# Five edits in one long transformer kernel: setup's sum of squares, the order of the parts of pair 1, a weight split, the first rotated query, and an output projection that is begun earlier

## The chip, the cores and the metric

The kernel runs on one core of a Trainium2 chip. A core has five engines that work side by side, each with its own list of instructions: TensorE (PE, matrix products, with its weight loads shown apart as PEld), VectorE (DVE), ScalarE (ACT), GpSimd (POOL) and SyncE (SP, which issues the transfers). They meet only at semaphores. The metric is device microseconds from start to end of one execution, as the median of three runs; lower is better.

## The reference, cut to what matters

The program computes two stacks of two layers each. The first two layers, in which all five edits lie, are:

```
h = concat([meta_tokens, x])                          # 16 + 512 = 528 rows of 1024
u = rms_norm(h, norm_pre[0])                          # edit A: the sum of squares of this norm
y = [u, u_prev - u] @ [[w_in], [mu * w_in]]           # r, k, v, g: 2048 columns each, and two low-rank parts
w, a = decay and gate from the low-rank parts         # edit B: the start of the 16 pairs of heads
for t: S = S * w_t + (S a_t) b_t^T + v_t k_t^T;  y_t = S r_t          # 32 heads of 64
h += rms_norm((group_norm(y) + bonus) * silu(g) @ w_out, norm_post[0])   # edit C: w_out's first weights
u = rms_norm(h, norm_pre[1])
c_q, c_kv, k_rope, g = split(u @ w_in)                # latent attention, 16 heads
q = rms_norm(c_q) @ w_q_up;  q_rope = rope(q[64:])    # edit D: the order of these in head 0
k, v = rms_norm(c_kv) @ w_kv_up
o = causal softmax(q k^T + q_rope k_rope^T) @ v
h += rms_norm((o * silu(g)) @ w_out, norm_post[1])    # edit E: begun inside head 15
```

All of it is in 32-bit floats. A second stack (a convolution and Fourier mixer, then grouped attention) follows and is not touched.

## The kernel before, in words

Activations lie transposed: 1024 features as KD = 8 blocks of 128 partitions, 528 rows along the free side, which TensorE takes in two halves of 264. Weights come through a ring of four slots of 128x1024, which SyncE fills in the order of the stream. Large projections are made from rounded parts: an operand is split into a high and a low part, and `split_products` (L1320 to L1322) adds high times high, high times low and low times high, so an output tile of KI = 16 row blocks costs 96 products (16 blocks, 3 parts, 2 halves).

There is no scheduler around the five places: each engine's program is written by hand and the order of its instructions is the order of the code. They follow one another so:

**Setup.** ScalarE squares the eight blocks of x (`act_norm`, L193). TensorE sums over partitions by multiplying each square with a matrix of ones (`pe_norm`, L207), ScalarE takes the root (L197).

**16 pairs of heads.** One loop on each engine; pair 0 is unrolled. Pair 0 projects straight from 32-bit operands. For the pairs after it the mixed input is split into parts once, 24 tiles of 128x528 in all: ScalarE rounds each (L488, the low buffer), VectorE subtracts (L498), ScalarE copies the high part (L492). VectorE does its share after the last form of pair 0 (`dve_pair`, L535 to L555). A pair's weights are rounded by ScalarE (`act_weights`, L439) and split by GpSimd (L564).

**18 passes of the state scan.** Straight code. ScalarE copies m_rows and later a_rows out of PSUM; VectorE makes the norm's and the gate's last steps (L1110, L1112).

**The first output projection.** `pool_c` splits its first two weight loads (`pool_split`, L1341 and L1344) and then the tail of the gated rows (L1754, L1760).

**Latent attention.** `pe_up` makes a head's key, raw rotated part, query and rotated part (L1952, and L1974 for the product with the rotation matrix); VectorE adds the rotation up (L1998). `pe_head` makes scores (L2017), turns the probabilities (L2045) and multiplies with the values (L2061); `act_head` takes exponentials (L1986), `dve_head` divides (L2115) and gates, `pool_head` copies the next values (L2153, L2155) and splits the gated rows of a finished head (L1760, L1764). Four heads are a turn; the last turn is unrolled.

**The second output projection.** `pe_project_mixer` calls `pe_tiles`: 8 output tiles in a loop of turns, each waiting for its bank of PSUM (`wide[0]` to `wide[3]`), its weights and the gated rows. ScalarE empties each tile (`act_project_mixer`).

Of the kernel before, what the change touches and what calls it, by code (L numbers as in the profile page):

```python
# [22 lines left out]
F32 = mybir.dt.float32  # L23
# [5 lines left out]
P = 128  # L29
# [116 lines left out]
def program(nc, x_in, stream, lora_in, par_in, con_in, dft_in, out, forms, mixed):  # L146


    with ExitStack() as ctx:
# [24 lines left out]
        const_set, eps_set = sem("const_set"), sem("eps_set")  # L174
# [25 lines left out]
        def pe_norm(pe, st, kt, width, sq, ps):  # L200
            w = ps(width)
            parts = [(w[:, b, :], slice(b * HALF, (b + 1) * HALF)) for b in range(2)] if width == L else [(w, slice(0, width))]
            for k in range(kt):
                st.sq += 1
                pe.wait_ge(sq_made, st.sq)
                for dst, cols in parts:
                    mm = pe.matmul(dst, ones, sq(k)[:, cols], start=k == 0, stop=k == kt - 1)  # L207
# [92 lines left out]
        def act_setup(act):  # L300
            act.wait_ge(eps_set, 2)
            act_norm(act, norm["act"], lambda k: x_t[:, k, :], KD, L, lambda k: mixed_in[:, 0, k, :], wide_ps(0), 0, D)
# [13 lines left out]
        def dve_setup(dve):  # L316
            dve.memset(epsilon[:, 0:1], RMS_EPS).then_inc(eps_set, 1)
            dve.memset(epsilon[:, 1:2], GN_EPS).then_inc(eps_set, 1)
# [122 lines left out]
        def act_pair(act, i, first, last=False):  # L441
# [9 lines left out]
            if not first:  # L451
# [41 lines left out]

        def dve_in_parts(dve):
            for n in range(SPLIT * KD):
# [4 lines left out]
        def dve_pair(dve, i, first):  # L500
# [42 lines left out]
            step(dve.tensor_tensor(a_inv[:, PAD:], a_kk[:, PAD:], a_a[:, PAD:], ALU.mult))  # L543
            after(12)
# [684 lines left out]
        def pe_tiles(pe, load, count, kt, rhs, width, loop=True, after=None, ready=None, split=None, order=None, credit=None, bank=0, begun=0):  # L1229
# [8 lines left out]
            def tile(j, t, n):  # L1238
# [3 lines left out]
                for i, k in enumerate(order or range(kt)):  # L1242
# [11 lines left out]
                    for b in range(2 if width == L else 1):  # L1254
                        dst = wide[(bank + t) % SLOTS][:, b, 0:HALF if width == L else width]
# [126 lines left out]

        splits_made = [SPLIT * (PAIRS - 1)]
# [100 lines left out]
        def act_project_mixer(act, load, m, gain, u_parts, width, parts, begin, regular, prelude=None):  # L1484
# [9 lines left out]
            for n in range(KD):  # L1494
                t = n % (SLOTS // 2)
                if n + 1 < KD:
# [5 lines left out]
                act_square(act, tile_ps(t, L), t % 2, n, L)  # L1502
                act.activation(halves(m[:, n, :], L), tile_ps(t, L), ACT.Copy).then_inc(tile_left, 1)
# [242 lines left out]
        def pool_c(pool):  # L1746
            pool.wait_ge(q["a_rows"], GROUPS * PAIRS)
# [195 lines left out]
        def pe_up(pe, H, x, j, first=False):  # L1943
# [21 lines left out]
            mm.then_inc(e["made"] if x % 2 == 0 else ring.done(k_load), 1)  # L1965
            if x % 2 == 0:
# [10 lines left out]
        def act_up(act, x, j, what):  # L1977
# [1033 lines left out]
```

## Time and profile before

| | before |
|---|---|
| median of 3 runs | 2309.0 us |
| the runs | 2307.81, 2309.0, 2319.52 us |
| the profiled execution, its own time | 2319.26 us |
| its span | 2317.5 us |
| mean granted TensorE clock | 0.97 |
| busy: TensorE, VectorE, GpSimd, ScalarE | 92%, 53%, 41%, 38% |

The busy shares are means over stages with very different limits. What an engine waits for at one place is read from the timeline of that place: a row gives the start, the length, the engine, the line, what is written from what, and in square brackets how long the engine had been idle and which instruction released it.

### The profile page before, as it was taken

What the parts mean: (1) busy time and instruction counts of PE and PEld (TensorE: products, weight loads), DVE (VectorE), ACT (ScalarE), POOL (GpSimd) and SP (SyncE); (2) the same over time, 40 slices, a digit from 0 to 9 for tenths busy, and PEclk for the clock granted to TensorE, in tenths of its full rate; (3) what the DMA queues carried; (4) which work ended last, traced back from release to release, by engine and by line L of the source; (5) the groups of instructions that cost most, each with busy time, mean ns of one, the idle gap of its engine ahead of it and who ended that gap; (6) DMA issues with size and microseconds to landing.
All of it is one profiled execution on the core that took longest, in us unless ns stands there. A gap on an engine that the chain in (4) does not pass through costs nothing.

```text
span 2317.5 us, 57546 instructions
## 1 busy us (share of the span) xinstructions
PE 2139.4 (92%) x23340; PEld 1806.1 (78%) x23340; DVE 1230.5 (53%) x1976; ACT 875.4 (38%) x2220; POOL 949.1 (41%) x609
## 2 busy tenths in 40 slices
PE   6799999997999999997989999999989899998997
PEld 4688998886888888886889966777779677776775
DVE  6755565564566666665126613554420566428674
ACT  1644444443655555554432122333322201202351
POOL 1133333333323323325535821222164498456355
PEclk8999999999999999997999999999989999999999
DMA  2234444447333433432322220101112332222102
GB/s 95 93 118 155 150 162 151 150 139 166 80 69 75 95 82 61 95 69 93 112 73 75 90 73 28 37 18 36 37 47 90 116 96 64 66 80 64 46 1 72
DMA packets 158981, 197.92 MB, mean 85 GB/s; under 512 B 121040, under 2 KB 123344, under 8 KB 156496
## 3 DMA queue, kind: packets, MB, share of 16 engines
q1 hardware_dynamic: 158800, 195.25, 28.3%
q8 instruction: 145, 2.38, 0.4%
q14 instruction: 36, 0.29, 0.0%
HBM read 156.24 MB, written 38.99 MB: 84 GB/s over the span
## 4 chain that ended last, share of the span: by engine, by line
PE 60%; issue 6%; DVE 5%; POOL 3%; ACT 2%; DVEq 0%; POOLq 0%; ACTq 0%
PE wide L833 10%; PE wide L1320 9%; PE wide L1321 9%; PE wide L1322 9%; PE wide L1952 5%; PE wide L2061 3%; PE wide L1840 2%; PE wide L2017 1%; PE wide L2637 1%; PE wide L2045 1%; PE wide L858 1%; PE wide L2317 1%; PE wide L2620 1%; POOL x_w L1130 1%; PE wide L2021 1%
## 5 line engine op out<-in xcount | busy, mean ns | idle before, releaser
L1320 PE MATMUL wide<-mixed_high,w_high_rwkv_in 128*128 128x264 f32 x720 | 211.1, 293 | 16.4 <-issue 9.3
L1322 PE MATMUL wide<-mixed_high,w_low_rwkv_in 128*128 128x264 f32 x720 | 206.8, 287 | 0.0
L564 POOL TENSOR_TENSOR w_low_rwkv_in<-weights,w_high_rwkv_in 128x1024 fp32r<-128x1024 f32 x45 | 107.7, 2409 | 175.6 <-ACT w_high_rwkv_in L439 175.6
L1130 POOL TENSOR_TENSOR x_w<-n,masks 128x192 f32<-128x192 f32 x48 | 28.8, 600 | 360.2 <-ACT n L1003 360.2
L355 PE MATMUL wide<-mixed_in,weights 128*128 128x264 f32 x672 | 161.0, 398 | 12.3 <-DVE mixed_in L325 12.3
L355 PEld LDWEIGHTS wide<-mixed_in,weights 128*128 128x128 f32 x672 | 127.9, 194 | 45.1 <-issue 16.2
L1320 PEld LDWEIGHTS wide<-mixed_high,w_high_rwkv_in 128*128 128x128 f32 x720 | 138.2, 192 | 29.1 <-issue 27.2
L1341 POOL TENSOR_TENSOR w_high<-weights,con 128x1024 fp32r<-128x1024 f32 x45 | 108.8, 2417 | 73.0 <-PE wide L1322 47.5
L1322 PEld LDWEIGHTS wide<-mixed_high,w_low_rwkv_in 128*128 128x128 f32 x720 | 138.2, 192 | 0.0
L833 PE MATMUL wide<-x_w,n_levels 64*64 64x64 f32 x2752 | 120.8, 223 | 4.3 <-DVE b_and_k L1067 0.3
L1067 DVE TENSOR_TENSOR b_and_k<-wide,b_k_masks 128x384 f32<-128x384 f32 (+1 forms) x160 | 75.4, 513 | 84.7 <-PE wide L891 84.7
L833 PE MATMUL wide<-e,x_w 64*64 64x64 f32 x2752 | 119.8, 219 | 0.1
L1344 POOL TENSOR_TENSOR w_low<-weights,w_high 128x1024 fp32r<-128x1024 f32 x45 | 118.4, 2632 | 3.5
L1952 PE MATMUL wide<-latents,weights 128*128 128x264 f32 x512 | 116.6, 386 | 0.9 <-ACT v_rows L1871 0.9
L1124 POOL TENSOR_TENSOR n_levels<-n,masks 128x192 f32<-128x192 f32 (+1 forms) x96 | 113.8, 1205 | 0.0
L833 PE MATMUL wide<-x_w,e 64*64 64x64 f32 x2176 | 101.7, 221 | 10.8 <-ACT e L1015 9.2
L1952 PEld LDWEIGHTS wide<-latents,weights 128*128 128x128 f32 x512 | 96.2, 190 | 17.3 <-issue 1.7
L833 PEld LDWEIGHTS wide<-x_w,n_levels 64*64 64x64 f32 x2752 | 99.0, 134 | 13.1 <-ACT x_w L1008 4.1
L1082 DVE TENSOR_TENSOR x_w<-wide,x_w 128x384 f32<-128x384 f32 (+1 forms) x176 | 92.0, 540 | 28.3 <-PE wide L833 22.6
L2153 POOL COPY v_now<-v_rows 16x128 f32 (+1 forms) x16 | 4.5, 281 | 247.6 <-PE wide L2061 203.4
L833 PEld LDWEIGHTS wide<-e,x_w 64*64 64x64 f32 x2752 | 100.7, 135 | 2.0 <-ACT e L1015 0.3
L1320 PE MATMUL wide<-u_high_mla,w_high_mla 128*128 128x264 f32 x336 | 96.4, 287 | 0.9 <-ACT inv_rms L1421 0.9
(397 smaller groups left out, 6407.1 us busy)
## 6 DMA issues: line engine op xcount, KB each, us to landing
weights<-in_stream SPq DMA_DIRECT2D x200, 512.0 KB, 3.6
forms<-form SPq DMA_DIRECT2D x16, 2020.5 KB, 6.3
forms_in<-forms SPq DMA_DIRECT2D x96, 144.0 KB, 4.5
forms_in<-forms SPq DMA_DIRECT2D x32, 288.0 KB, 4.5
gate_bonus<-forms SPq DMA_DIRECT2D x16, 576.0 KB, 4.0
r_ahat_r<-forms SPq DMA_DIRECT2D x32, 144.0 KB, 3.4
mixed<-gate_bonus SPq DMA_DIRECT2D x14, 264.0 KB, 2.1
gated<-mixed SPq DMA_DIRECT2D x14, 264.0 KB, 4.8
```

The source lines that it names most:

```text
L355: mm = pe.matmul(dst[:, b, 0:HALF], ring.slot(load)[:, k * P:(k + 1) * P], rhs[:, k, b * HALF:(b + 1) * HALF], start=k == 0, stop=k == kt - 1)
L564: pool.tensor_tensor(w_in[1][:, at, :], ring.slot(load), w_in[0][:, at, :].bitcast(F32), ALU.subtract).then_inc(w_split, 1)
L833: mm = pe.matmul(out[rows], lhsT[rows], rhs[rows], start=start, stop=stop)
L1067: dve.tensor_tensor(b_k[:, par_, hd, chunks[0]:chunks[-1] + 1, :, :].rearrange("p c s n -> p c (s n)"), b_k_bank(arg, hd)[:, 0:n * width]. ...
L1082: dve.tensor_tensor(both, inv_bank[g][:, 0:2 * n].rearrange("p (s n) -> p s n", s=2)[:, :, 0:m], both, ALU.add).then_inc(q["xw_added"], 1)
L1124: return pool.tensor_tensor(n_lvl[:, first:last, grp(g), :], n_all[:, grp(g), :].unsqueeze(1).to_broadcast([P, n, GC, C]), b_con[:, 1 + fi ...
L1320: pe.matmul(dst, w[0], x[0], start=start, stop=False)
L1321: pe.matmul(dst, w[0], x[1], start=False, stop=False)
L1322: return pe.matmul(dst, w[1], x[0], start=False, stop=stop)
L1341: pool.tensor_tensor(w_hi[:, load % 2, :].rearrange("p (k n) -> p k n", k=KD), ring.slot(load).rearrange("p (k n) -> p k n", k=KD), ones.u ...
L1344: pool.tensor_tensor(w_lo[:, load % 2, :], ring.slot(load), w_hi[:, load % 2, :].bitcast(F32), ALU.subtract).then_inc(w_split, 1)
L1952: mm = pe.matmul(dst[:, b, 0:HALF], w[:, k * P:(k + 1) * P], latents[:, k0 + k, b * HALF:(b + 1) * HALF], start=k == 0, stop=k == kt - 1)
```

## The change

Five edits, all in the order or the place of work; no transfer is added or taken away.

A. Setup: VectorE adds squares 1 to 6 onto square 0 (into `diff[:, 0]`, unused there); TensorE multiplies the ones matrix with square 7 and with that sum only.

B. Pair 1: the first three of VectorE's 24 subtractions go into pair 0, behind `kk_inv`; ScalarE's rounding of pair 1's second weights goes among the 24 tiles.

C. GpSimd's split of the first output projection's two first loads waits for m_rows and no longer for a_rows.

D. Head 0: the product with the rotation matrix is made before the query's eight products, into another bank.

E. Head 15: behind its scores TensorE makes seven of 16 row blocks of the second output projection's first tile (into `wide[3]`; the head's own values go to `wide[1]`). GpSimd splits that projection's two first loads behind the last copy of values, before the splits of heads 12 to 15. The projection's tiles are straight code.

```diff
         def pe_norm(pe, st, kt, width, sq, ps):
...
+            pe.wait_ge(sq_made, kt)
+            for dst, cols in parts:
+                pe.matmul(dst, ones, sq(kt - 1)[:, cols], start=True, stop=False)
+            pe.wait_ge(eps_or_x_added, EPS + kt - 2)
+            for dst, cols in parts:
+                mm = pe.matmul(dst, ones, diff[:, 0, cols], start=False, stop=True)
             mm.then_inc(n_summed, 1)
...
         def dve_setup(dve):
...
+            for k in range(1, KD - 1):
+                dve.wait_ge(sq_made, k + 1)
+                if k > 1:
+                    dve.wait_ge(eps_or_x_added, EPS + k - 1)
+                dve.tensor_tensor(diff[:, 0, :], mixed_in[:, 0, 0, :] if k == 1 else diff[:, 0, :], mixed_in[:, 0, k, :], ALU.add).then_inc(eps_or_x_added, 1)
...
             for n in range(n_tiles + 2):
+                if n == 2 * KD + 2:
+                    act_weights(act, 1, 2)
...
+        IN_AHEAD = 3
+
         def dve_in_parts(dve):
+            dve_in_low(dve, range(IN_AHEAD, SPLIT * KD))
+
+        def dve_in_low(dve, tiles):
+            for n in tiles:
                 j, k = divmod(n, KD)
                 dve.wait_ge(s["in_rounded"], n + 1)
...
             step(dve.tensor_tensor(a_inv[:, PAD:], a_kk[:, PAD:], a_a[:, PAD:], ALU.mult))
+            if first:
+                dve_in_low(dve, range(IN_AHEAD))
...
+        def pool_split_now(pool, load, parts):
+            hi, lo = parts
+            ring.wait_full(pool, load)
+            pool.tensor_tensor(hi.rearrange("p (k n) -> p k n", k=KD), ring.slot(load).rearrange("p (k n) -> p k n", k=KD),
+                               ones.unsqueeze(1).to_broadcast([P, KD, P]), ALU.mult).then_inc(w_high, 1)
+            splits_made[0] += 1
+            pool.wait_ge(w_high, splits_made[0])
+            pool.tensor_tensor(lo, ring.slot(load), hi.bitcast(F32), ALU.subtract).then_inc(w_split, 1)
...
         def pool_c(pool):
-            pool.wait_ge(q["a_rows"], GROUPS * PAIRS)
+            pool.wait_ge(q["m_rows"], GROUPS * PAIRS)
             pool_split(pool, (FIRST["rwkv_out"], 2), w_rwkv)
...
+            if first:
+                ring.wait_full(pe, q_load, j)
+                pe.wait_ge(e["evac"], 1)
+                for b in range(2):
+                    mm = pe.matmul(wide[1][:, b, 0:HALF], mcon("rot_mla", P), q_rope_raw[:, b * HALF:(b + 1) * HALF], start=True, stop=True)
+                mm.then_inc(e["made"], 1)
+                product(wide[2], wq, 0, Q_TILES).then_inc(e["made"], 1)
+                return
...
             else:
+                pe_out_begin(pe, H)
                 pe.wait_ge(e["pt"], 6 * H + 6)
+            pv = wide[1] if ends else wide[3]
...
+        OUT_BEGUN = 7
+
+        def pe_out_begin(pe, H):
+            load = FIRST["mla_out"]
+            pe.wait_ge(e["gated"], 2 * H + 2)
+            pe.wait_ge(w_split, seen["pe"].splits + 1)
+            for k in range(OUT_BEGUN):
+                pe.wait_ge(y_split, STORED + k + 1)
+                cols = slice(k * P, (k + 1) * P)
+                for b in range(2):
+                    split_products(pe, wide[3][:, b, 0:HALF], [w[:, load % 2, cols] for w in w_out], gated_parts(k, b), k == 0, False)
...
             if last and x == 3:
-                pool_split(pool, (FIRST["mla_out"], 2), w_out)
                 pool_split_head(pool, H, y_low)
                 return
-            pool.wait_ge(e["pv"], H + 2)
             if last and x == 2:
+                ring.wait_used(pool, of_pair(3)[0], j)
                 for k in range(H - 2, H + 1):
                     pool_split_head(pool, k, y_low)
                 return
+            pool.wait_ge(e["pv"], H + 2)
             pool_v(pool, H + 2, x % 2)
+            if last and x == 1:
+                for load in range(FIRST["mla_out"], FIRST["mla_out"] + 2):
+                    pool_split_now(pool, load, [w[:, load % 2, :] for w in w_out])
...
-            pe_project_mixer(pe, FIRST["mla_out"], gated_parts, split=w_out, ready=lambda i: pe.wait_ge(y_split, STORED + i + 1))
+            pe_project_mixer(pe, FIRST["mla_out"], gated_parts, split=w_out, ready=lambda i: pe.wait_ge(y_split, STORED + i + 1),
+                             loop=False, begun=OUT_BEGUN, first_bank=3)
...
-            with act.Fori(1, PAIRS - 1) as i:
+            act_pair(act, 1, False, weights=False)
+            with act.Fori(2, PAIRS - 1) as i:
                 act_pair(act, i, False)
```

The order of the instructions at three places follows. The first is VectorE's program at the end of pair 0 (`low_k` is the low buffer of the first eight tiles of the input), before:

```order
L543 TENSOR_TENSOR kk_inv<-kk,a 128x528
L545 TENSOR_TENSOR form<-kk_inv,p_inv 128x528
L551 TENSOR_TENSOR form<-wide,form 128x264
L551 TENSOR_TENSOR form<-wide,form 64x264 x2
L555 SCALAR_TENSOR_TENSOR form<-tanh_g,wide 128x528
L498 TENSOR_TENSOR low_k<-mixed_in,low_k 128x528 x8
L498 TENSOR_TENSOR low_r<-mixed_in,low_r 128x528 x8
```

and VectorE's program at the same place after:

```order
L557 TENSOR_TENSOR kk_inv<-kk,a 128x528
L512 TENSOR_TENSOR low_k<-mixed_in,low_k 128x528 x3
L561 TENSOR_TENSOR form<-kk_inv,p_inv 128x528
L567 TENSOR_TENSOR form<-wide,form 128x264
L567 TENSOR_TENSOR form<-wide,form 64x264 x2
L571 SCALAR_TENSOR_TENSOR form<-tanh_g,wide 128x528
L512 TENSOR_TENSOR low_k<-mixed_in,low_k 128x528 x5
L512 TENSOR_TENSOR low_r<-mixed_in,low_r 128x528 x8
```

Three of the eight subtractions of `low_k` now stand ahead of the last five instructions that make the forms. The second place is TensorE's program at head 0 (`wide<-latents,weights` are the up-projections, `mla_tables` holds the rotation matrix), before:

```order
L1840 MATMUL wide<-weights,latents 128x512 x8
L1952 MATMUL wide<-latents,weights 128x264 x20
L1974 MATMUL wide<-squares_or_out,mla_tables 128x264 x2
L2186 UNCONDITIONAL_BRANCH
L2186 ISA
L2006 ISA
L2017 MATMUL wide<-squares_or_out 128x264 x2
```

and TensorE's program there after:

```order
L1867 MATMUL wide<-weights,latents 128x512 x8
L1979 MATMUL wide<-latents,weights 128x264 x12
L1997 MATMUL wide<-squares_or_out,mla_tables 128x264 x2
L1979 MATMUL wide<-latents,weights 128x264 x8
L2240 UNCONDITIONAL_BRANCH
L2240 ISA
L2041 ISA
L2052 MATMUL wide<-squares_or_out 128x264 x2
```

The two rotation products have moved ahead of the query's eight. The third place is GpSimd's program in the last heads (`v_now` are copies of values, `y_low_mla_last` and `y_high_mla` the split of a head's gated rows, the `w_` names the split of a weight load), before:

```order
L2155 COPY v_now<-v_rows 128x512
L1760 TENSOR_TENSOR y_low_mla_last<-gated,con 128x528
L1764 TENSOR_TENSOR y_low_mla_last<-gated,y_low_mla_last 128x528
L1760 TENSOR_TENSOR y_high_mla<-gated,con 128x528
...
L1341 TENSOR_TENSOR w_high_mla_out<-weights,con 128x1024
L1344 TENSOR_TENSOR w_low_mla_out<-weights,w_high_mla_out 128x1024
```

and GpSimd's program there after:

```order
L2205 COPY v_now<-v_rows 128x512
L1403 TENSOR_TENSOR w_high_mla_out<-weights,con 128x1024
L1407 TENSOR_TENSOR w_low_mla_out<-weights,w_high_mla_out 128x1024
L1403 TENSOR_TENSOR w_high_mla_out<-weights,con 128x1024
L1407 TENSOR_TENSOR w_low_mla_out<-weights,w_high_mla_out 128x1024
L1787 TENSOR_TENSOR y_low_mla_last<-gated,con 128x528
L1791 TENSOR_TENSOR y_low_mla_last<-gated,y_low_mla_last 128x528
L1787 TENSOR_TENSOR y_high_mla<-gated,con 128x528
```

The four weight instructions have moved from behind the splits of heads 12, 13 and 14 (nine instructions) to a place ahead of them.

## Rows read from the trace of the kernel before

**Rows 1.** The page: busy time, share of the span and instructions of each engine.

```profile
PE 2139.4 (92%) x23340; PEld 1806.1 (78%) x23340; DVE 1230.5 (53%) x1976; ACT 875.4 (38%) x2220; POOL 949.1 (41%) x609
```

**Rows 2.** Timeline, 0 to 60: start, length, engine, line, out<-in, [idle before <-releaser].

```profile
5.96 4.37 ACT L193 ACTIVATE mixed_in<-x 128x528 f32<-128x528 f32 x8
...
10.16 10.19 PE L207 MATMUL wide<-mixed_in,con 128*128 128x264 f32 x32 [10.16 <-DMA con<-in_con]
...
20.39 0.70 ACT L197 ACTIVATE inv_rms<-wide,epsilon 128x528 f32<-128x528 f32 x1 [8.75 <-PE wide L207]
```

**Rows 3.** Timeline, 58 to 135: VectorE at the end of pair 0, TensorE's restart.

```profile
86.84 0.70 DVE L543 TENSOR_TENSOR kk_inv<-kk,a 128x528 f32<-128x528 f32 x1
...
90.17 2.65 DVE L498 TENSOR_TENSOR low_k<-mixed_in,low_k 128x528 fp32r<-128x528 f32 x4
...
91.69 0.56 PE L1320 MATMUL wide<-mixed_high,w_high_rwkv_in 128*128 128x264 f32 x1 [6.68 <-ACT mixed_high L492]
```

**Rows 4.** Timelines, 101 to 165: ScalarE, GpSimd and TensorE in pair 1.

```profile
113.33 1.70 ACT L492 ACTIVATE mixed_high<-mixed_in 128x528 fp32r<-128x528 f32 x3
114.93 0.59 ACT L450 ACTIVATE k<-wide 128x528 f32<-128x528 f32 x1
...
116.55 2.35 POOL L564 TENSOR_TENSOR w_low_rwkv_in<-weights,w_high_rwkv_in 128x1024 fp32r<-128x1024 f32 x1 [30.99 <-ACT w_high_rwkv_in L439]
...
119.00 0.56 PE L1320 MATMUL wide<-mixed_high,w_high_rwkv_in 128*128 128x264 f32 x1 [9.28 <-issue]
```

**Rows 5.** Timelines, 1040 to 1130: ScalarE, VectorE and GpSimd, end of the scan.

```profile
1049.88 0.35 ACT L1011 ACTIVATE m_v<-wide 128x192 f32<-128x192 f32 x1
...
1060.58 0.71 DVE L1110 TENSOR_TENSOR gate_bonus<-y_ln,gate_bonus 128x528 f32<-128x528 f32 x1 [0.88 <-ACT y_ln L1034]
...
1073.54 1.99 DVE L1110 TENSOR_TENSOR gate_bonus<-y_ln,gate_bonus 128x528 f32<-128x528 f32 x1 [3.08 <-ACT y_ln L1034]
1075.56 2.73 DVE L1112 SCALAR_TENSOR_TENSOR gate_bonus<-gate_bonus 128x528 f32<-128x528 f32 x1
...
1072.62 2.34 POOL L1341 TENSOR_TENSOR w_high_rwkv_out<-weights,con 128x1024 fp32r<-128x1024 f32 x1
1075.04 2.69 POOL L1344 TENSOR_TENSOR w_low_rwkv_out<-weights,w_high_rwkv_out 128x1024 fp32r<-128x1024 f32 x1
1080.58 1.30 POOL L1760 TENSOR_TENSOR z_low<-gated,con 128x528 fp32r<-128x528 f32 x1 [2.86 <-DMA gated<-mixed]
...
1098.81 15.70 POOL L1754 TENSOR_TENSOR z_low<-gated,z_low 128x528 fp32r<-128x528 f32 x10 [1.63 <-ACT z_low L1711]
```

**Rows 6.** Timeline, 1375 to 1430: TensorE at head 0.

```profile
1394.61 9.14 PE L1952 MATMUL wide<-latents,weights 128*128 128x264 f32 x40 [0.89 <-ACT v_rows L1871]
...
1408.38 3.98 PE L2017 MATMUL wide<-squares_or_out 128*128 128x264 f32 x8 [3.74 <-DVE sq_sum L1998]
```

**Rows 7.** Timelines, 1640 to 1760: TensorE and VectorE in heads 14 and 15.

```profile
1672.25 2.42 PE L2045 MATMUL wide<-con,probs 128*16 128x128 f32 x15 [0.70 <-ACT squares_or_out L1986]
1674.60 3.52 PE L2061 MATMUL wide<-probs_turned,v_now 16*128 16x272 f32 x16
...
1691.11 3.50 PE L2045 MATMUL wide<-con,probs 128*16 128x128 f32 x15 [8.77 <-DVE probs L2115]
...
1700.88 0.57 PE L1320 MATMUL wide<-y_high_mla,w_high_mla_out 128*128 128x264 f32 x1
...
1668.57 0.83 DVE L2115 TENSOR_SCALAR probs<-probs,row_sum 128x528 f32<-128x528 f32 x2
...
1685.48 2.72 DVE L2115 TENSOR_SCALAR probs<-probs,row_sum 128x528 f32<-128x528 f32 x2
```

**Rows 8.** Stretches: length; busy PE, PEld, DVE, ACT, POOL; clock, DMA share, GB/s.

```profile
1408.40:1412.40 4.00, 4.00 (x10) 2.51 (x11) 0.00 (x0) 0.00 (x0) 0.00 (x0) 0.57 0.00 0
1691.10:1701.20 10.10, 10.10 (x32) 7.32 (x33) 0.00 (x0) 2.28 (x6) 9.12 (x4) 0.50 0.00 0
1724.90:1736.50 11.60, 11.60 (x97) 11.60 (x97) 0.71 (x1) 3.12 (x4) 4.78 (x2) 1.00 0.30 90
```

More of the change, by code:

```diff
@@ L439, in act_weights, with act_pair @@
             act.activation(w_in[0][:, (1 + j) % 2, :], ring.slot(1 + j), ACT.Copy).then_inc(w_high, 1)
-        def act_pair(act, i, first, last=False):
+        def act_pair(act, i, first, last=False, weights=True):
             if first:
@@ L450, in act_pair @@
             act.activation(real(a_k), wide[2][:, :, 0:HALF], ACT.Copy).then_inc(s["k_copied"], 1)
-            if not first:
+            if weights:
                 act_weights(act, i, 2)
@@ L1227, in over_tiles, with pe_tiles @@
                     body(j, t, per_turn * j + t)
-        def pe_tiles(pe, load, count, kt, rhs, width, loop=True, after=None, ready=None, split=None, order=None, credit=None, bank=0, begun=0):
+        def pe_tiles(pe, load, count, kt, rhs, width, loop=True, after=None, ready=None, split=None, order=None, credit=None, bank=0, begun=0, first_bank=0):
             st, per = seen["pe"], kt // KD
@@ L1254, in tile @@
                     for b in range(2 if width == L else 1):
-                        dst = wide[(bank + t) % SLOTS][:, b, 0:HALF if width == L else width]
+                        dst = wide[first_bank if begun and n == 0 else (bank + t) % SLOTS][:, b, 0:HALF if width == L else width]
                         if split:
@@ L1482, in pe_project_mixer, with act_project_mixer @@
             pe_sum(pe, L, KD, KD + 1, (sq_sum[:, 0:L], sq[:, 1, :]), sum_bank(3, L))
-        def act_project_mixer(act, load, m, gain, u_parts, width, parts, begin, regular, prelude=None):
+        def act_project_mixer(act, load, m, gain, u_parts, width, parts, begin, regular, prelude=None, first_bank=0):
             st = seen["act"]
@@ L1975, in pe_up, with act_up @@
                 mm.then_inc(e["made"], 1)
-        def act_up(act, x, j, what):
+        def act_up(act, x, j, what, first=False):
             q_load, k_load = of_pair(x)
@@ L1981, in act_up @@
             if x % 2 == 0:
-                act.wait_ge(e["made"], 4 * pair + 1 + what)
+                act.wait_ge(e["made"], 4 * pair + (4 if first and what == 2 else 1 + what))
             else:
@@ L1986, in act_up, with dve_rope @@
             act.activation(halves(dst, L), src[:, :, 0:HALF], ACT.Copy).then_inc(e["evac"], 1)
-        def dve_rope(dve, j, x):
+        def dve_rope(dve, j, x, first=False):
             pair = (PER_TURN * j + x) // 2 if isinstance(j, int) else PER_TURN // 2 * j + x // 2
@@ L1992, in dve_rope @@
             dve.tensor_tensor(q_rope, q_rope_raw, mcon("cos_mla", L), ALU.mult).then_inc(e["rope"], 1)
-            dve.wait_ge(e["made"], 4 * pair + 4)
-            dve.tensor_tensor(halves(sq[:, 0, :], L), wide[3][:, :, 0:HALF], halves(mcon("sin_mla", L), L), ALU.mult).then_inc(e["rope"], 1)
+            dve.wait_ge(e["made"], 4 * pair + (3 if first else 4))
+            dve.tensor_tensor(halves(sq[:, 0, :], L), (wide[1] if first else wide[3])[:, :, 0:HALF], halves(mcon("sin_mla", L), L), ALU.mult).then_inc(e["rope"], 1)
             dve.wait_ge(e["rope"], 6 * pair + 2)
@@ L2202, in act_mla @@
             for what in range(3):
-                act_up(act, 0, 0, what)
+                act_up(act, 0, 0, what, first=True)
             over_heads(act, act_head)
@@ L2210, in dve_mla @@
             dve.drain().then_inc(e["gated"], 2)
-            dve_rope(dve, 0, 0)
+            dve_rope(dve, 0, 0, first=True)
             dve.wait_ge(d["stats_set"], 3)
@@ L2808, in _ @@
             act_lora(act)
-            act_pair(act, 0, True)
+            act_pair(act, 0, True, weights=False)
             act_in_parts(act)
-            with act.Fori(1, PAIRS - 1) as i:
+            act_pair(act, 1, False, weights=False)
+            with act.Fori(2, PAIRS - 1) as i:
                 act_pair(act, i, False)
@@ L2817, in _ @@
             act_mla(act)
-            act_project_mixer(act, FIRST["mla_out"], m_mla, "even", u_even, SEQ, w_out, w_even_first, w_parts2)
+            act_project_mixer(act, FIRST["mla_out"], m_mla, "even", u_even, SEQ, w_out, w_even_first, w_parts2, first_bank=3)
             act_even(act)
```

31 lines of the change are left out of this document (11 added, 20 removed).

## The prediction, made before the changed kernel had run

> **What bounds the kernel now.** I read the page first: TensorE is busy for 92% of the span, the next engine (VectorE) for 53% [rows 1]. So work taken from another engine is worth something only where TensorE stands idle for it, and each of the five edits sits at such a place. I then listed TensorE's waits, longest first, and read the timeline around the five places: the first norm, where TensorE's 32 records are the only thing that ScalarE's root waits for [rows 2]; the start of pair 1, with idle stretches of 6.68 and 9.28 us [rows 3, 4]; the end of the state scan, where VectorE's two gate instructions take 1.99 and 2.73 us against 0.71 a pass earlier [rows 5]; the first head of latent attention, idle 3.74 us [rows 6]; the last head, idle 8.77 us [rows 7]. Last I looked at the granted clock: after the idle stretches of rows 6 and 7 it is 0.57 and 0.50 of full speed, that is wholly or partly the 1.2 GHz level, while a projection tile runs at 1.00 [rows 8].
>
> **Setup's squares.** TensorE now makes 16 products with the ones matrix (32 records) in 10.19 us, 0.64 each, from 10.16 to 20.35; the root starts at 20.39 [rows 2]. After, four are left: two over the eighth square, done by ScalarE at 5.96 + 4.37 = 10.33, and two over VectorE's sum. VectorE adds six times; an add of this shape with both inputs in SBUF takes 2.65 / 4 = 0.66 us [rows 3], and with the wait for the one before some 0.75. It can start with the second square, at 7.1, and ends near 11.6, while TensorE is at its first two products: hidden. Four products cost 2.5 us at the row's mean and 5.1 at twice that; they start from rest, so I take 3.8. The root then starts at 14.2 instead of 20.4: **-6.1 us**. Ends: -7.5 (mean rate); -2.4 (each add takes twice 0.75, the sum is ready at 16.1, and TensorE's last two products follow). All that comes next in setup waits for this root, so the gain is passed on.
>
> **Pair 1.** VectorE's first subtraction for the split input stands behind five form instructions at 90.17; moved behind `kk_inv` it starts at 87.5, the first tile is whole 2.7 us earlier, and TensorE starts near 89.0 instead of 91.69 [rows 3]. That alone is given back: the fourth subtraction stands behind the form instructions, which are 3 x 0.66 = 2.0 us later themselves, so it ends at 90.17 + 2.65 = 92.8 as it does now. ScalarE paces the 24 tiles: its copies end at 115.03 now, begin when the first subtraction ends (90.17 + 0.66), and so take (115.03 - 90.83) / 23 = 1.05 a tile; the fourth tile stands at 94.0 now and at 92.8 then, 1.2 us ahead. The weight rounding put among them takes 1.0 of that (from the end of the copy of k, 115.52, to GpSimd's start, 116.55), so the last tiles end 0.2 earlier [rows 3, 4]. What stays is the other half. TensorE's next weights are now rounded after the copy of k (114.93) and split by GpSimd from 116.55 to 118.90; TensorE starts at 119.00 [rows 4]. Rounded eight tiles earlier, they are split by about 110, and what is late next is the copy of k, which empties the PSUM bank: 114.93 - 0.2 + 0.59 = 115.3. **-3.6 us**, kept as far as TensorE, the busiest engine, sets the pace of the pairs that follow. Ends: -5 and -1.5 (a clock step of either sign in the eight tiles).
>
> **The split before the scan's last pass.** GpSimd's four weight instructions wait now for ScalarE's a_rows, and the last two run at 1072.62 and 1075.04; with the other semaphore all four run after ScalarE's last m_rows, at 1050.2 [rows 5]. VectorE's L1110 ends 0.57 us after the first of these, and L1112 0.56 after the second; both together lose 1.99 + 2.73 - 1.42 = 3.3 us [rows 5], and the scan's first state is the next that VectorE computes. That goes. What is late next: GpSimd's next work begins with a DMA at 1080.58 that the edit does not move, and ends at 1098.81 - 1.63 = 1097.18; its ten tile instructions, 15.70 us on the chain that ended last, can start 1.6 us earlier and no more [rows 5]. Against it stands pass 15, which has VectorE and TensorE without slack between 1050 and 1061. The trace shows no weight split there. Ends of its cost: 0, and the whole GpSimd work, four times 2.35 [rows 4]; I take 3.1, near the 3.3 that the same four instructions cost VectorE now. Net **+1.5 us**, from -1.6 to +7.8.
>
> The Trainium skill (SBUF — State Buffer, "Who interferes with whom") says that a VectorE instruction with two SBUF inputs, or a tensor_scalar in a two-port mode, and a GpSimd instruction that reads SBUF exclude each other for the whole instruction, and that one with a PSUM input is not caught. L1110 and L1112 agree. It speaks against this edit: by it the norm's and the state's instructions of pass 15 are caught, and the net stays near +1.5; it lets the x_w additions (PSUM input) go free, and if they waited too, the net would be the upper end, +7.8.
>
> **First head.** The rotated product stood behind q's eight products and its VectorE part behind that: TensorE idles 3.74 us until 1408.38 [rows 6]. In 9.14 us there are 20 products, so eight are 3.7 us; put behind the rotation they run beside VectorE's five additions. Now late next is q's copy, 0.6 us after TensorE's end: start near 1405.4, -3.0. The idle stretch shrinks to 0.7 us, so the clock should not fall, and the first score group should take 3.98 x 0.57 = 2.3 us [rows 6, 8]: -1.7. **-4.7 us**; ends -5.0 and -3.0.
>
> **Last head.** Seven of the 16 row blocks of output tile 0, 42 of 96 products, fit the idle 8.77 us: 11.60 x 42 / 96 = 5.1 [rows 7, 8]. For this GpSimd's weight split moves before the splits of heads 12 to 14, which brings it, and two of those, beside head 14's softmax; its share instructions took 0.83 us without GpSimd work, the last head's 2.72 beside it [rows 7]. So the collision moves a head ahead: I let head 14's transposes start 4.5 us later than 1672.25, of ends 0 and 9.4 (the four instructions). The last head's softmax is then nearly free, some 4 us shorter, so its transposes start about where they do now, 1691.6, but after work instead of idleness: transposes and values take 2.42 + 3.52 = 5.9 us as in head 14, instead of 1691.11 to 1700.88 = 9.8 at clock 0.50 [rows 7, 8]. They end at 1697.5, 3.4 earlier; then 54 products are left, 6.5 us instead of 11.7. Next late are tile 1's weights, which on GpSimd queue behind head 15's split: 0.9 us of the 8.5 go back. **-7.5 us**, from -3 to -10.3. The tiles run as straight code now, the loads are the same.
>
> **Sum.** -6.1 - 3.6 + 1.5 - 4.7 - 7.5 = -20.4 us. The profiled run took 2319.26 us, span 2317.5; the median of the three shown is 2309.0. 2319.3 would become 2298.9; from the median I forecast **2289 us** (2288.6).
>
> **Rivals.** (1) GpSimd's moved splits cost more: pass 15 loses 6 us and head 14 the whole 9.4. Then the scan edit is +4.4 and the last head -2.6: -6.1 - 3.6 + 4.4 - 4.7 - 2.6 = -12.6, about 2296, or 2306 where a run lies, as two of the four before, 10 us above the others. For it: VectorE's 2.72 [rows 7]; against: TensorE has other work in pass 15. Chance 0.22. (2) The collisions are absorbed: -1.6 for the scan and -10.3 for the last head give -26.3, 2283 and below. For it: head 14's TensorE still waits 0.70 us for ScalarE, so a little lateness is free [rows 7]. Chance 0.14. (3) Slower: the output projection loses its loop, and straight code stalls TensorE at each of tiles 1 to 7. It decides from 20.4 / 7 = 2.9 us a tile; at the 5 us that would be half a tile, the net is +14.6, 2324. Against it: the tile in the loop is already 11.60 us of unbroken products [rows 8], and the rwkv projection is straight code. Chance 0.04. (4) The setup sum doesn't come off the path because the adds end late: -2.4 there, 2292; inside the forecast's own range.
>
> **Chances.** The forecast with its own range, 2283 to 2297, has 0.60. Half a per cent, about what a measurement can tell from no change, is 11.5 us, so faster means below 2297.5. Faster: 0.60 + 0.14 and a few of rival 1, 0.77; same 0.19; slower 0.04. The range for 8 in 10 is 2277 to 2303.
>
> **What would show it.** The root of setup near 14 us, not 20; TensorE's wait before pair 1's third projection shorter by some 3.6 us and ended by the copy of k; L1110 and L1112 at 0.7 us each before the scan's last pass, but VectorE instructions of 2 us between 1050 and 1061; the first head's wait gone with no half clock behind it; the last head's wait filled with mla_out products, head 14's transposes waiting on VectorE. I am wrong if pass 15 or head 14 lengthens by more than 6 us, if setup's adds stand on the path, or if the straight tiles take more than 12 us.

## The result and the profile after

| | before | after |
|---|---|---|
| median | 2319.1 us (14 runs, 2307.8 to 2321.8) | 2303.9 us (14 runs, 2301.3 to 2307.5) |
| profiled execution, span | 2319.26, 2317.5 us | 2304.1, 2302.3 us |

The medians differ by 15.2 us. The ratio over all runs is 0.9948, 95% interval 0.9935 to 0.9961, or some 12 us: it counts the five runs of the kernel before that lie below 2313, which its median leaves out (the means are 2316.3 and 2304.0). The forecast was 2289, so 15 us too low, and the time lies 0.9 us above the upper end of the range for 8 in 10, 2277 to 2303. Two things make that up: 10 us are the starting point (2309.0, where 14 runs give 2319.1), 5 us the sum (-20.4, where the profiled pair gives -15.2).

To find the 5 us I laid TensorE's list of products in the two traces side by side and took, for the same product, its start after less its start before (a minus sign: earlier after the change):

| at | TensorE's lead | the stretch gives | forecast |
|---|---|---|---|
| setup's projections | -5.6 | -5.6 | -6.1 |
| start of the scan's last third | -9.7 | -4.1 | -3.6 |
| second tile of the first output projection | -9.0 | +0.6 | +1.5 |
| just before head 0 (no edit between) | -7.5 | +1.5 | 0 |
| behind head 0's scores | -12.1 | -4.7 | -4.7 |
| just before head 14's transposes | -12.1 | 0.0 | 0 |
| behind head 14 | -3.9 | +8.2 | +4.5 |
| second tile of the second output projection | -16.3 | -12.3 | -12.0 |
| the end | -15.1 | +1.1 | 0 |

One pair of executions reads such a stretch to a microsecond or so, not to a tenth: at the end of the pairs the lead is -10.2, and in the first two thirds of the scan, where no edit lies, it goes to -7.2 and back.

The rows behind it, first ScalarE and GpSimd, TensorE and VectorE in setup and pair 1 (timeline; columns as in [rows 2]):

```profile
7.76 3.96 DVE L325 TENSOR_TENSOR diff<-diff,mixed_in 128x528 f32<-128x528 f32 x5
12.14 1.97 PE L209 MATMUL wide<-diff,con 128*128 128x264 f32 x4
14.15 0.70 ACT L198 ACTIVATE inv_rms<-wide,epsilon 128x528 f32<-128x528 f32 x1 [2.74 <-PE wide L209]
...
83.45 0.56 PE L1336 MATMUL wide<-mixed_high,w_high_rwkv_in 128*128 128x264 f32 x1 [4.00 <-ACT mixed_high L501]
...
101.59 2.37 POOL L580 TENSOR_TENSOR w_low_rwkv_in<-weights,w_high_rwkv_in 128x1024 fp32r<-128x1024 f32 x1 [21.56 <-ACT w_high_rwkv_in L446]
...
109.37 0.59 ACT L457 ACTIVATE k<-wide 128x528 f32<-128x528 f32 x1
...
110.02 0.59 PE L1336 MATMUL wide<-mixed_high,w_high_rwkv_in 128*128 128x264 f32 x1 [7.30 <-ACT k L457]
```

The root starts at 14.15, not 20.39 [rows 2]: VectorE's five additions, 3.96 us in all, are over at 11.7, while TensorE is at its first products. Behind pair 1's second projection it is now the copy of k that releases TensorE, where the weights did [rows 4]. Next VectorE, GpSimd and TensorE around the scan's end and head 0:

```profile
1040.81 2.91 DVE L1111 SCALAR_TENSOR_TENSOR y_centred<-y_sum,y_rows 128x576 f32<-128x576 f32 x1
1043.64 1.01 DVE L1098 TENSOR_TENSOR x_w<-wide,x_w 128x384 f32<-128x384 f32 x2
...
1049.55 1.58 DVE L1073 TENSOR_SCALAR state_decayed<-state,p_chunk 128x64 f32<-128x64 f32 x1
...
1066.26 0.71 DVE L1126 TENSOR_TENSOR gate_bonus<-y_ln,gate_bonus 128x528 f32<-128x528 f32 x1 [3.13 <-ACT y_ln L1050]
1067.01 0.71 DVE L1128 SCALAR_TENSOR_TENSOR gate_bonus<-gate_bonus 128x528 f32<-128x528 f32 x1
...
1040.75 2.35 POOL L1357 TENSOR_TENSOR w_high_rwkv_out<-weights,con 128x1024 fp32r<-128x1024 f32 x1 [2.56 <-ACT m_v L1027]
...
1397.93 2.28 PE L2052 MATMUL wide<-squares_or_out 128*128 128x264 f32 x8 [0.78 <-ACT squares_or_out L2021]
```

The norm's instruction of the same pass in the kernel before:

```profile
1050.47 0.76 DVE L1095 SCALAR_TENSOR_TENSOR y_centred<-y_sum,y_rows 128x576 f32<-128x576 f32 x1
```

The two gate instructions are at 0.71 each, against 1.99 and 2.73 [rows 5]. In their place four VectorE instructions of pass 15 are longer beside the weight split, by 4.7 us in all; the two longest are the norm's (2.91 us against 0.76) and a state instruction (1.58 against 0.25). Head 0 waits 0.78 us and its scores take 2.28, not 3.98 [rows 6]. Now VectorE, GpSimd and TensorE in heads 14 and 15:

```profile
1655.45 2.35 POOL L1403 TENSOR_TENSOR w_high_mla_out<-weights,con 128x1024 fp32r<-128x1024 f32 x1
1657.88 2.35 POOL L1407 TENSOR_TENSOR w_low_mla_out<-weights,w_high_mla_out 128x1024 fp32r<-128x1024 f32 x1
...
1657.93 3.97 DVE L2165 TENSOR_SCALAR probs<-probs,row_sum 128x528 f32<-128x528 f32 x2
...
1664.80 3.50 PE L2082 MATMUL wide<-con,probs 128*16 128x128 f32 x15 [5.40 <-DVE probs L2165]
1668.23 5.94 PE L2098 MATMUL wide<-probs_turned,v_now 16*128 16x272 f32 x16
...
1683.35 2.41 PE L2082 MATMUL wide<-con,probs 128*16 128x128 f32 x15
1685.69 3.52 PE L2098 MATMUL wide<-probs_turned,v_now 16*128 16x272 f32 x16
```

Head 14 now looks as the last head did in [rows 7]: TensorE waits 5.40 us for VectorE's shares, and then transposes and values take 9.4 us where they took 5.9. The busy times of that stretch (columns as in [rows 8]) give the reason:

```profile
1398.00:1400.40 2.40, 2.40 (x10) 1.62 (x12) 0.00 (x0) 0.00 (x0) 0.00 (x0) 1.00 0.00 0
1664.80:1674.20 9.40, 9.40 (x32) 6.80 (x33) 0.00 (x0) 2.28 (x6) 3.68 (x3) 0.55 0.00 0
```

The granted clock is 0.55 behind the new wait, nearly all of it the 1.2 GHz level, and 1.00 in head 0, where a wait went.

### The profile page after: what moved, and what is told of

The parts are those of the page before. It is cut to its first block, busy times and chain, and to the rows that moved or that the text cites. A ratio compares the mean times of both kernels' runs of the same rounds, so it can differ in the third digit from the quotient of the medians.

```text
span 2302.3 us, 57462 instructions
## 1 busy us (share of the span) xinstructions
PE 2135.9 (93%) x23316; PEld 1802.0 (78%) x23316; DVE 1236.8 (54%) x1982; ACT 876.0 (38%) x2220; POOL 949.0 (41%) x609
## 4 chain that ended last, share of the span: by engine, by line
PE 59%; issue 6%; DVE 4%; POOL 4%; ACT 2%; POOLq 1%; DVEq 0%; DMA 0%; ACTq 0%; SPq 0%
PE wide L849 9%; PE wide L1336 9%; PE wide L1337 9%; PE wide L1338 9%; PE wide L1979 5%; PE wide L2098 3%; PE wide L1867 2%; PE wide L2052 1%; PE wide L2691 1%; PE wide L2082 1%; PE wide L2371 1%; PE wide L2674 1%; POOL x_w L1146 1%; PE wide L874 1%; PE wide L2056 1%
## 5 line engine op out<-in xcount | busy, mean ns | idle before, releaser
L362 PE MATMUL wide<-mixed_in,weights 128*128 128x264 f32 x672 | 161.6, 399 | 12.4 <-DVE mixed_in L332 12.3
L1336 PEld LDWEIGHTS wide<-mixed_high,w_high_rwkv_in 128*128 128x128 f32 x720 | 137.4, 191 | 25.7 <-issue 15.2
```

The source lines that it names most:

```text
L362: mm = pe.matmul(dst[:, b, 0:HALF], ring.slot(load)[:, k * P:(k + 1) * P], rhs[:, k, b * HALF:(b + 1) * HALF], start=k == 0, stop=k == kt - 1)
L1336: pe.matmul(dst, w[0], x[0], start=start, stop=False)
```

## The experiments

All times are medians. The kernels ran on several chips, and the chip of the changed kernel's own 14 runs is not on record. The kernel before has medians from 2316.8 to 2319.1 us on them, so a comparison across chips is good to some 2 us.

### The last head: undo_head15, split_only, split_head12

undo_head15 takes the last head's edit back:

```diff
-                pe_out_begin(pe, H)
...
-                             loop=False, begun=OUT_BEGUN, first_bank=3)
+                             loop=True)
```

and GpSimd's split stands behind heads 12 to 14 again. 

> The changed kernel (2303.9 us) with the last head's edit alone taken back: the weight split stands behind heads 12 to 14 again, nothing of the output projection is begun, its tiles are a loop. Theory 1 (the edit gains 12.1 us in the last head and loses 7.9 in head 14, of which 4.7 is waiting and 3.3 half clock): the time is 4.2 us more, about 2308.1, head 14 waits 0.7 us and the last head 8.8. Rival, my own step (the edit is worth 7.5): 2311.4. Second question, the two levels that the 14 runs of the kernel before show (four at 2307.8 to 2309.3, nine at 2318.5 to 2321.8), where the changed kernel's 14 lie between 2301.3 and 2307.5: if this edit took the upper level away, runs near 2316 come back here.

Measured: 2307.7 us (7 runs, one of them at 2294.9), 3.8 more than the changed kernel, near theory 1 and not 7.5. (The ratio to the kernel before is 0.9948 for both, so by that measure the edit's net worth is nearer nothing.) TensorE in heads 14 and 15:

```profile
1662.58 2.42 PE L2081 MATMUL wide<-con,probs 128*16 128x128 f32 x15 [0.70 <-ACT squares_or_out L2021]
...
1681.43 3.50 PE L2081 MATMUL wide<-con,probs 128*16 128x128 f32 x15 [8.77 <-DVE probs L2164]
```

Both waits are as theory 1 has them. No run comes near 2316 (the highest is 2309.0), so this edit is not what took the upper level away.

split_only leaves `pe_out_begin` out alone (`loop=False` stays, `begun` goes). 

> The changed kernel, but TensorE begins nothing of the output projection in the last head; GpSimd's weight split stays at its new place, behind the last copy of values. It shows the price of the moved split by itself. Theory 1 (GpSimd's four weight instructions and VectorE's share instructions exclude each other): head 14's TensorE waits about 5.4 us and runs at half clock after it, as in the changed kernel, and the last head's wait falls from 8.8 to some 4.5 us; time about 2308.1 + 8 - 4 = 2312. Rival (head 14 is late for another reason, for example because the seven row blocks and their weights are prepared): head 14 waits 0.7 us, the last head some 4.5, time about 2304.

Measured: 2306.8 us (6 runs, 2302.8 to 2313.3; the profiled one is the 2313.3), between the two forecasts (2312 and 2304), so the times don't decide. The trace does; TensorE in heads 14 and 15:

```profile
1668.34 3.50 PE L2081 MATMUL wide<-con,probs 128*16 128x128 f32 x15 [5.40 <-DVE probs L2164]
1671.78 3.70 PE L2097 MATMUL wide<-probs_turned,v_now 16*128 16x272 f32 x16
...
1684.57 3.50 PE L2081 MATMUL wide<-con,probs 128*16 128x128 f32 x15 [4.87 <-DVE probs L2164]
```

The wait of 5.40 us is there without any of the begun products: the split makes it. What follows the wait is not of one size: the values take 3.70 us here and 5.94 in the changed kernel.

split_head12 moves the four weight instructions one head earlier:

```diff
-            if last and x == 1:
+            if last and x == 0:
                 for load in range(FIRST["mla_out"], FIRST["mla_out"] + 2):
```

> The changed kernel with GpSimd's four weight instructions one head earlier, behind the copy of values in head 12, so that they lie beside head 13's softmax, where TensorE has 9 us of up-projections for head 14 to do. Theory 1: head 14's wait goes back to 0.7 us and its half clock goes, head 13 loses 0 to 3 us; time 2296 to 2299. Rival (the collision moves with the split and costs the same in head 13): about 2304. Third possibility: the weights are not in their slots yet and GpSimd waits for them, which shows as idle time of GpSimd ended by a transfer; then between the two.

Measured: 2296.2 us (5 runs, 2292.5 to 2297.1), ratio to the kernel before 0.9902 (0.9886 to 0.9917). VectorE, GpSimd and TensorE in heads 13 and 14:

```profile
1638.45 2.94 DVE L2165 TENSOR_SCALAR probs<-probs,row_sum 128x528 f32<-128x528 f32 x2
...
1638.40 2.36 POOL L1407 TENSOR_TENSOR w_low_mla_out<-weights,w_high_mla_out 128x1024 fp32r<-128x1024 f32 x1
...
1644.22 2.41 PE L2082 MATMUL wide<-con,probs 128*16 128x128 f32 x15
...
1660.35 2.42 PE L2082 MATMUL wide<-con,probs 128*16 128x128 f32 x15 [0.70 <-ACT squares_or_out L2021]
1662.69 3.52 PE L2098 MATMUL wide<-probs_turned,v_now 16*128 16x272 f32 x16
```

The collision has moved (2.94 us for two shares), but TensorE has no wait there, since head 14's up-projections fill head 13. Across head 14 TensorE gains 8.2 us on the changed kernel. Theory 1 holds in wait, clock and time.

### The scan's edit: undo_scan, swap_undo_scan

```diff
-            pool.wait_ge(q["m_rows"], GROUPS * PAIRS)
+            pool.wait_ge(q["a_rows"], GROUPS * PAIRS)
```

> The changed kernel with the scan's edit alone taken back (GpSimd's first two weight splits of the first output projection wait for a_rows again). By the traces, TensorE was 9.55 us ahead of the kernel before at the start of pass 15 and 9.27 at the end of the projection's first tile, so the edit is worth about nothing: 2303.6. My prediction (it costs 1.5): 2302.4. Rival (the collision that goes is worth its 3.3 us): 2307. VectorE's gate instructions L1126 and L1128 before the last pass should take 2.0 and 2.7 us again.

Measured: 2301.4 us (6 runs from 2293.6 to 2305.2), 2.5 less than the changed kernel; the rival's 2307 is above every run. In the trace the two gate instructions take 1.96 and 2.73 us again. Its profiled run, 2293.6, gave the idea of the next group.

> The changed kernel with the exchange and with the scan's edit taken back. Without the two levels a difference of 1 us to the changed kernel with the exchange can be told. My prediction's term (the edit costs 1.5): 1.5 us less than that kernel. By two pairs of traces it costs 0.3 or gains 1.3: the same within 1.5 us. Rival (it is worth the 3.3 us of the two gate instructions): 3.3 us more.

Measured: 2299.05 against 2300.61 of after_swap on the same chip: the edit costs 1.6, about as forecast. The spreads (2296.0 to 2301.8; 2298.5 to 2301.9) overlap, so a gain of 3.3 is out, the cost itself only likely. The two pairs of traces agree with it: across the scan's end TensorE loses 0.6 us by the edit (changed kernel and undo_scan) and 1.6 (after_swap and swap_undo_scan).

### The two levels: before_a to before_d, and two steps against them

Of the 25 runs of the kernel before on the chip of after_early nine lay between 2306.4 and 2310.8, fourteen between 2317.9 and 2321.7, and two between. Theory 2 below says that these two levels come from one place, the attention input of the second stack, where a weight split of GpSimd and a gate of VectorE become ready at nearly the same time; its rival says that they come from elsewhere. The gain product is VectorE's next instruction there, and TensorE needs it. 

> The kernel before itself. If this run falls in the lower level (near 2307): by theory 2 its trace shows in the second stack's attention input one TensorE wait on the gain product instead of two (2.23 and 5.06 us in the upper one), and the two traces part there by 8 us or more; by the rival they part at another place.

> The kernel before itself once more, for the same reading: theory 2 has the two levels part in the second stack's attention input, the rival elsewhere.

> The kernel before itself. In the lower level (near 2307) theory 2 expects one TensorE wait on the gain product in the second stack's attention input instead of two, and the traces parting there by 7 to 8 us; the rival, another place. In the upper level it tells nothing new.

> The kernel before itself, for the same reading as before_c: in the lower level one wait on the gain product in the second stack's attention input (theory 2) or another place (rival).

Measured: 2321.0, 2320.5, 2310.25, 2321.4; before_c fell in the lower level. GpSimd, VectorE and TensorE in the second stack's attention input, before_c:

```profile
2131.88 0.68 DVE L2579 SCALAR_TENSOR_TENSOR z_odd<-tanh_odd,z_odd 128x512 f32<-128x512 f32 x1
2132.48 0.48 DVE L2487 TENSOR_SCALAR with_gain<-q_k,par 128x512 f32<-128x512 f32 x1
2133.02 2.35 POOL L1341 TENSOR_TENSOR w_high<-weights,con 128x1024 fp32r<-128x1024 f32 x1 [7.52 <-PE wide L1322]
2133.52 1.10 PE L2477 MATMUL wide<-with_gain,second_tables 128*128 128x512 f32 x2
```

and before_d:

```profile
2137.67 2.48 POOL L1341 TENSOR_TENSOR w_high<-weights,con 128x1024 fp32r<-128x1024 f32 x1 [6.19 <-PE wide L1322]
2137.86 2.83 DVE L2579 SCALAR_TENSOR_TENSOR z_odd<-tanh_odd,z_odd 128x512 f32<-128x512 f32 x1
...
2140.62 2.56 DVE L2487 TENSOR_SCALAR with_gain<-q_k,par 128x512 f32<-128x512 f32 x1
...
2143.23 2.08 PE L2477 MATMUL wide<-with_gain,second_tables 128*128 128x512 f32 x2 [4.92 <-DVE with_gain L2487]
```

Where GpSimd comes 0.2 us ahead of VectorE's gate, gate and gain product each wait a split instruction out and TensorE stands 4.92 us; where VectorE comes 1.1 us ahead, TensorE does not wait. GpSimd waits there for TensorE's tile, which a half clock after an earlier wait of 2.23 us stretches. The 7.7 us behind that earlier wait, before_c and then before_d (columns as in [rows 8]):

```profile
2123.30:2131.00 7.70, 7.65 (x19) 5.41 (x20) 7.57 (x5) 1.15 (x2) 2.20 (x1) 0.60 0.00 2
2129.30:2137.00 7.70, 7.66 (x25) 5.54 (x26) 7.58 (x5) 1.16 (x2) 2.18 (x1) 0.79 0.01 3
```

So the *longer* half clock (0.60 against 0.79 in the mean) lets VectorE through first. Of the ten traces with this order of instructions, two have it, before_c and undo_scan, and only these two lack the second wait. From ahead of the earlier wait to behind this place before_d falls from 6.0 to 11.1 us behind before_c, and the profile of the kernel before from 2.5 to 9.0; undo_scan's run of 2293.6 and the changed kernel's profile part there from 4.0 to 10.6. The place is thus worth 5.1 to 6.6 us of the 9 to 11 between the levels. Most of the rest comes at head 0 and in the last head, before_c:

```profile
1411.13 2.29 PE L2017 MATMUL wide<-squares_or_out 128*128 128x264 f32 x8 [3.74 <-DVE sq_sum L1998]
...
1692.16 3.51 PE L2045 MATMUL wide<-con,probs 128*16 128x128 f32 x15 [8.76 <-DVE probs L2115]
1695.60 3.67 PE L2061 MATMUL wide<-probs_turned,v_now 16*128 16x272 f32 x16
```

Behind the same waits of 3.74 and 8.8 us the scores take 2.29 us here and 3.98 in [rows 6], and the values are over 7.1 us after the first transpose, where 1691.11 to 1700.88 in [rows 7] is 9.8.

after_swap puts the gain product ahead of the gate:

```diff
-                if i > G_KV:
-                    gate(i - G_KV - 1)
                 if i + 1 < len(NORMED):
...
                     dve_qk_weights(dve, i + 1)
+                if i > G_KV:
+                    gate(i - G_KV - 1)
```

> The changed kernel with two VectorE instructions exchanged in the second stack's attention input, far from the five edits: the gain product that TensorE waits for (L2541) now stands ahead of the gate (L2633). Theory 2 (the two levels of the times, 2308 and 2319 for the kernel before, come from this place: GpSimd's weight split starts 0.3 us before the gate in most runs and 1.2 us after it in some, by how long the half clock lasted there, and in the first case TensorE waits 5.02 us and runs at half clock after it): the 5.02 us wait goes, runs lie at one level near 2294 to 2297. Rival (the levels come from elsewhere, say the transfers or the chip): the spread stays and the time falls by 0 to 2 us, 2302 to 2304.

> The kernel before with the same exchange and nothing else. Theory 2: no run near 2319 any more, one level at 2306 to 2310; the difference to the changed kernel with the exchange is then the change's own size without the levels, by the traces 12 to 14 us. Rival: runs on both levels, 2308 and 2319, as without the exchange.

> The changed kernel with the weight split in head 12 and the exchange: the two places are far apart, so by both theories their gains add: 2296.2 - 8 = 2288 (by the rival of theory 2: 2294 to 2296).

Measured: 2300.6 (2298.5 to 2301.9), 2315.4 (2310.2 to 2320.4) and 2292.5 (2290.1 to 2293.6). The wait of 2.23 went, one of 5.32 stayed: the expectation of one low level failed. The third kernel lies between its two forecasts (2288 and 2294 to 2296).

after_early makes the gain product directly behind the rotation's sum:

```diff
                 dve.tensor_tensor(y, y, rot_sin[:], ALU.add).then_inc(o["dve"], 1)
+            ahead()
             n = i - G_KV - K_LATER
```

(with the counts of `STEPS` moved to suit). 

> The changed kernel; in the second stack's attention input VectorE makes the next gain product (L2541) directly behind the sum of the rotation (L2555), ahead of the reciprocal, the product behind it and the gate. With the exchange alone TensorE still waited 5.32 us there, since the product stood behind the reciprocal and then beside GpSimd's split. Theory 2: both waits (2.23 and 5.02 us in the changed kernel) are under 1 us and the half clock of 6.8 us behind them goes; against the changed kernel's upper level (2304) 2.2 + 5.0 + about 3 = 10 us less, 2294. Rival (what is taken off TensorE's waits comes back as a later wait, VectorE being the late one): 2299 to 2301, as with the exchange.

> The kernel before with the same step. Theory 2: 10 us under its upper level, about 2309, and no run above 2313. Rival (the levels of the kernel before come from another place): runs up to 2320 as before, median 2314 to 2316 as with the exchange.

> The changed kernel with the weight split in head 12 and this step: by theory 2 2296.2 - 10 = 2286 to 2288; by its rival 2292, as with the exchange.

Measured: 2299.1 (2297.3 to 2302.0), 2316.7 (2307.1 to 2319.6; ratio 0.9998, 0.9979 to 1.0016) and 2290.2 (2288.8 to 2292.0; ratio 0.9894, 0.9865 to 0.9923). TensorE, after_early:

```profile
2119.50 2.07 PE L2531 MATMUL wide<-with_gain,second_tables 128*128 128x512 f32 x2 [4.79 <-DVE with_gain L2541]
```

The rival holds: VectorE itself is late there, and the wait comes back one product on. The traces show that runs part at this place, but not that the levels come from it alone. That a reordering of VectorE removes the levels is refuted: the kernel before still has runs from 2307 to 2320 with it. head12_early is the fastest kernel of all, some 14 us under the changed one (across chips), and lies between its two forecasts.

### The other terms: early_undo_pair1, early_undo_setup, early_undo_head0

Each takes one edit back from after_early: pair 1's (`IN_AHEAD = 0`, the weights rounded in `act_pair`), setup's (the 32 products again), head 0's (the rotation behind the query).

> The changed kernel with this step and with pair 1's edit taken back. By the traces of the kernel before and of the changed one the edit is worth 4.4 us (TensorE 5.5 us ahead after setup's projections, 9.9 ahead behind pair 1), my prediction says 3.6: so 3.6 to 4.4 us more than the changed kernel with this step. Rival (the gain is one clock step of either kernel and not the rounding eight tiles earlier): within 1.5 us of it.

> The changed kernel with the earlier gain product (2299.1 us), and setup's edit taken back. By the traces TensorE's first projection starts 6.24 us later without the edit, of which 5.5 are left when setup's projections end; my prediction says 6.1. So 2304.6 to 2305.3. Rival (the gain is absorbed before the pairs, for example by a longer half clock in setup): under 2301.

> The changed kernel with the earlier gain product, and head 0's edit taken back. By the traces the edit is worth 4.2 us (3.0 of waiting and some 1.2 of half clock in the first score group), my prediction says 4.7: 2303.3 to 2303.8, with the wait of 3.74 us back. Rival (only the wait counts): 2302.1. Second rival (the next heads absorb it): 2299.

Measured: 2302.6, on the chip of after_early: 3.5 more, though the spreads overlap (2295.8 to 2306.3, and 2297.3 to 2302.0). 2304.9 and 2305.0, on another chip: 5.8 and 5.9 more, or by the ratios to the kernel before (0.9956 and 0.9958 against 0.9939) 3.9 and 4.4. The rivals of setup and head 0 (under 2301; 2302.1 and 2299) lie below every run; that of pair 1 (within 1.5 us) lies below the median difference. In the traces the three steps are 4.5 us at pair 1, 5.2 at the end of setup and 5.7 at head 0, where the wait is back:

```profile
1400.73 4.37 PE L2044 MATMUL wide<-squares_or_out 128*128 128x264 f32 x8 [3.74 <-DVE sq_sum L2025]
```

## Why the prediction was wrong

**The starting point.** The text saw that two of four runs lay 10 us above the others and took 2309.0, the median of the three shown, though every term came from a profiled run at 2319.26. From there the same sum gives 2298.9, inside the range, and 5.0 us below the result. Of the 9 to 11 us between the levels, 5.1 to 6.6 are the race in the second stack, which no edit touches and which the changed kernel's profile has lost as well:

```profile
2110.65 2.07 PE L2531 MATMUL wide<-with_gain,second_tables 128*128 128x512 f32 x2 [2.23 <-DVE with_gain L2541]
...
2124.54 2.07 PE L2531 MATMUL wide<-with_gain,second_tables 128*128 128x512 f32 x2 [5.02 <-DVE with_gain L2541]
```

The rest lies mostly at head 0 and in the last head, where the one lower-level trace (before_c) has less half clock. So the terms of these two heads, sized on an upper-level run, were taken off a lower-level time that in part had these gains already.

**The last head, head 14's term.** The step that failed: "So the collision moves a head ahead: I let head 14's transposes start 4.5 us later than 1672.25". They start 4.7 later (5.40 - 0.70), so the collision's size came out right, in part by luck: 4.5 was picked between ends of 0 and 9.4 and not worked out. Left out was what that wait does next. Transposes and values take 9.4 us behind it, not 5.9 [rows 7]: 8.2 in all. The same price, half clock behind a wait, had been booked as a gain for head 0 and for the last head; where the edit made a wait it was forgotten. That is 3.7 us of the 5.2 by which the sum was off. split_only shows that the split alone makes the wait, and split_head12, where wait and half clock are gone, is 7.7 us faster than the changed kernel. The last head itself gave 12.3, forecast as 12.0 (4.5 + 7.5).

**Stretches without an edit.** +1.5 us before head 0 and +1.1 behind the projection, where the two traces have their half clocks at other places; the sum had 0 for them. These 2.6 us may be chance of the pair of executions. The other terms together were some 1 us too cautious.

**What held.** Setup: the root at 14.15, forecast 14.2; 5.6 kept by the traces, 5.8 or 3.9 by the times, forecast 6.1. Pair 1: 4.1 by the traces, 3.5 by the times, forecast 3.6, and the copy of k is what is late next. The scan: gate instructions at 0.71, the collisions in pass 15 instead, +0.6, +0.6 and +1.6 by three pairs of traces, forecast +1.5. Head 0: 4.7 by the traces, forecast 4.7. Rival 3 is out: from the second tile of the straight projection to its last TensorE's lead stays at 16.3 us. Rival 1 came near the size of head 14 (8.2 of its 9.4), but not by its cause, a longer collision, and was wrong on pass 15.

All three collisions show VectorE waiting for GpSimd with no semaphore between them, so the engines do not meet at semaphores alone, as the first section has it: head 14's shares take 3.97 us beside the split and 0.83 without, pass 15's norm 2.91 and 0.76, the second stack's gate 2.83 and 0.68. The rule of the Trainium skill (SBUF — State Buffer, "Who interferes with whom") is borne out by all three, and the two x_w additions beside the split, which read PSUM, took 1.01 us together (one alone 0.56 in the kernel before), as the rule lets them.

## What to carry to other kernels

Price a new wait of TensorE twice: its own length, and the half clock behind it until the granted clock is back; whoever books that clock as a gain where a wait goes must book it as a loss where one comes. Book it as a range: behind head 14's 5.40 us the next stage began 9.1 to 9.9 us after the first transpose in eight traces and 7.0 us after it in a ninth, against 5.7 without the wait. GpSimd work that must lie beside VectorE's belongs in a stage in which TensorE has other work queued, not merely earlier; here head 13's 9 us of up-projections hid it. Take the base of a forecast from the execution that the durations come from, or from many runs; three runs of a kernel with two levels don't tell which is the usual one.

## What the hardware showed unexpectedly

One GpSimd instruction that starts 0.2 us ahead of VectorE's, and not 1.1 us behind it, costs the program 5.1 to 6.6 us, and a longer half clock just before (0.60 in the mean over 7.7 us, not 0.79) is the case that ends sooner, in both traces that have it, since it delays GpSimd past VectorE. And one and the same wait of TensorE, 3.74 us at head 0, was followed by scores of 2.29 us in one execution and 3.98 in another: the half clock behind a wait is not the same every time.
